# Split the first modulation weights: scale half first, the shift added as a row

**Profiler page.** The page is one execution under the profiler, slowest core; times in us unless marked ns, Lnnn a source line. Parts: engine busy times, 40 slices in busy tenths (PEclk is TensorE's granted clock), DMA queues, the critical chain, the costliest instruction groups (busy, mean ns, idle before and its releaser), DMA issues.

```text
span 472.5 us, 5543 instructions; the slowest of 8 cores (464.1 to 472.5 us)
## 1 busy us (share of the span) xinstructions
PE 402.9 (85%) x2107; PEld 307.3 (65%) x2107; DVE 331.5 (70%) x484; ACT 253.8 (54%) x348; POOL 90.0 (19%) x73
## 2 busy tenths in 40 slices
PE   0483699999999999987999876689596999998984
PEld 0360488678876767865777775556375888886853
DVE  0482557996899999209899915773674988987884
ACT  3871445768520302179666436562544868776671
POOL 1001300000366660447688000000000000000000
PEclk9988599999999999999899998879888999999988
DMA  8999815746026745547440499229956599999951
GB/s 211 331 337 313 283 29 171 199 51 116 20 90 202 260 162 162 194 156 263 144 150 2 141 313 328 108 91 322 344 157 245 198 331 337 339 313 344 322 216 44
DMA packets 24568, 98.53 MB, mean 209 GB/s; under 512 B 1899, under 2 KB 6102, under 8 KB 18398
## 3 DMA queue, kind: packets, MB, share of 16 engines
q1 hardware_dynamic: 24542, 98.19, 64.0%
HBM read 96.09 MB, written 2.10 MB: 208 GB/s over the span
## 4 chain that ended last, share of the span: by engine, by line
PE 65%; DMA 12%; DVE 10%; ACT 6%; issue 4%; SPq 1%; DVEq 0%; ACTq 0%
PE pp L889 17%; PE pp L891 16%; PE pp L890 16%; DMA region<-in_w_ffn_down 5%; PE pp L884 3%; DMA region<-in_w_ada 2%; DMA region<-in_x 2%; ACT rounded L447 2%; DMA region<-in_w_out 2%; DVE rounded L455 2%; PE pp L1038 2%; PE pp L1115 1%; PE pp L1131 1%; PE pp L1151 1%; DVE region L1561 1%
## 5 line engine op out<-in xcount | busy, mean ns | idle before, releaser
L889 PE MATMUL pp<-rounded,rounded 128*128 128x512 f32 (+2 forms) x404 | 164.6, 408 | 16.5 <-DVE rounded L1609 4.2
L455 DVE TENSOR_TENSOR rounded<-region,rounded 128x1024 fp32r<-128x1024 f32 (+1 forms) x110 | 132.6, 1252 | 37.2 <-ACT rounded L447 36.9
L891 PE MATMUL pp<-rounded,rounded 128*128 128x512 f32 (+2 forms) x404 | 158.2, 391 | 0.0
L890 PE MATMUL pp<-rounded,rounded 128*128 128x512 f32 (+2 forms) x404 | 158.1, 391 | 0.0
L447 ACT ACTIVATE rounded<-region 128x1024 fp32r<-128x1024 f32 (+1 forms) x118 | 115.7, 1023 | 63.2 <-PE pp L891 28.7
L889 PEld LDWEIGHTS pp<-rounded,rounded 128*128 128x128 f32 x404 | 78.3, 194 | 45.9 <-issue 18.9
L890 PEld LDWEIGHTS pp<-rounded,rounded 128*128 128x128 f32 x404 | 78.6, 195 | 15.7 <-issue 1.4
L891 PEld LDWEIGHTS pp<-rounded,rounded 128*128 128x128 f32 x404 | 78.0, 193 | 16.0
L884 PE MATMUL pp<-ident,region 128*128 128x128 f32 x178 | 30.0, 325 | 18.8 <-ACT region L795 6.3
L884 PEld LDWEIGHTS pp<-ident,region 128*128 128x128 f32 x178 | 24.8, 168 | 27.0 <-issue 9.6
L1460 DVE TENSOR_SCALAR_CACHE_REDUCE region<-region,ss 128x1024 bf16<-128x1024 f32 x32 | 40.9, 1278 | 1.1
(11 more groups left out here) (234 smaller groups left out, 480.1 us busy)
## 6 DMA issues: line engine op xcount, KB each, us to landing
region<-in_w_ada SPq DMA_DIRECT2D x24, 1024.0 KB, 11.8
region<-in_w_in SPq DMA_DIRECT2D x17, 1024.0 KB, 5.6
region<-in_w_gate_up SPq DMA_DIRECT2D x16, 1024.0 KB, 8.1
region<-in_w_ffn_down SPq DMA_DIRECT2D x11, 1024.0 KB, 12.2
region<-in_w_gate_up SPq DMA_DIRECT2D x8, 768.0 KB, 7.9
region<-in_x SPq DMA_DIRECT2D x9, 512.0 KB, 9.6
region<-in_w_out SPq DMA_DIRECT2D x4, 1024.0 KB, 9.9
region<-in_w_branch_rec SPq DMA_DIRECT2D x2, 1024.0 KB, 8.9
```

What stands on the lines that cost most here:

```text
L455: engine.tensor_tensor(p["lo"], p["raw"], p["hi"].bitcast(F32), ALU.subtract).then_inc(lo_dve if name == "dve" else lo_pool, 1)
L889: pe.matmul(out, ah, bh, start=start, stop=False)
L890: pe.matmul(out, ah, bl, start=False, stop=False)
L891: return pe.matmul(out, al, bh, start=False, stop=stop)
```

**Timings so far.**

| | before |
|---|---|
| median of 3 runs, us | 474.94 |
| profiled execution, us | 474.26 |
| its span on the slowest core, us | 472.5 |
| busy TensorE / VectorE / ScalarE / GpSimd, us | 402.9 / 331.5 / 253.8 / 90.0 |
| chain that ended last, by engine | PE 65%, DMA 12%, DVE 10%, ACT 6%, issue 4% |
| DMA, GB/s, mean of the span | 208 |

**Reference program.**

```python
mod = (c_act @ w_ada[layer] + b_ada[layer])[:, None, :]
sh1, sc1, g1, sh2, sc2, g2 = jnp.split(mod, 6, axis=-1)
h = rmsnorm(x, norm1_w[layer]) * (1.0 + sc1) + sh1
proj = h @ w_in[layer]
cq, k, v, ki, wi, rq, rf, ri, rg, gates = jnp.split(proj, IN_POINTS, axis=-1)
cq = rmsnorm(cq, q_norm_w[layer])
q = (cq @ w_uq[layer]).reshape(B, S, N_ATTN_HEADS, ATTN_HEAD_DIM)
qi = (cq @ w_uq_idx[layer]).reshape(B, S, N_IDX_HEADS, IDX_HEAD_DIM)
```

**Modification.** The eight chunks of the first modulation weights become eight of the same size by halves: four with the scale columns, loaded first, and four with the shift columns, loaded after the first weights and the key and value weights. The scale alone releases the scaling of the first weights (now 392 columns, own part too). Index keys and own tile are multiplied together from unmodulated x; the modulated copy of the own tile and its split go. The sums of the shift half, its columns, and its products with the weights stand between the index key products and halves of the key and value products; for the own tile the shift comes as a row added by a matmul with ones, for the keys as a column as before. The log bounds are computed earlier, and the modulation of x for later stages is spread differently. The buffers move accordingly (not shown). The core of the diff:

```diff
-    for k in range(KD):
-        chunk(("ada1", k), ("A2", "A3", "A0", "A1", "C0", "S0", "S1", "A0")[k], (1, 2 * D), rows_of(w_ada, k, 1, 0, 2 * D), summed=(rows_summed, k + 1))
+    def ada_pair(part, q, slot):
+        src = w_ada[2 * q * P:(2 * q + 2) * P, (1 - part) * D:(2 - part) * D].rearrange("(k p) c -> p k c", p=P)
+        chunk(("ada1", part, q), slot, (2, D), src, summed=(rows_summed, 4 * part + q + 1))
+
+    for q in range(4):
+        ada_pair(0, q, ("A2", "A3", "A0", "A1")[q])
+    for q in range(2):
+        chunk(("first", q), f"R{q}", (4, W_FIRST), rows_of(T["w_first"], 4 * q, 4, 0, W_FIRST), [2 * W_FIRST] * 2, FIRST_RING, ("scaled",))
+    splits = 0
+    tenant["R0"] = tenant["R1"] = (shift_full, 1)
+    chunk("kv", "A1", (KD, 2 * P), rows_of(w_in, 0, KD, C_K, 2 * P), summed=(shift_full, 2))
+    for q, slot in enumerate(("X0", "X1", "X2", "A0")):
+        tenant.setdefault(slot, (tr_full, 16))
+        ada_pair(1, q, slot)
+    chunk("uq", "X1", (4, 512), T["w_both_uq"].rearrange("(k p) c -> p k c", p=P), [SLOT])
     tenant["C0"] = (shift_full, 3)
...
-        load(*[("ada1", k) for k in range(4)])
+        load(*[("ada1", 0, q) for q in range(4)])
         sp.dma_start(valid[:, :], T["tile_valid"]).then_inc(valid_loaded, 16)
-        load(*[("ada1", k) for k in range(4, 7)], ("first", 0), ("ada1", 7), ("first", 1), "kv", "uq")
-        sp.wait_ge(rows_summed, 7)
+        load(("first", 0), ("first", 1))
+        sp.wait_ge(tr_full, 16)
         sp.dma_start(lbr, T["lb_logits"].rearrange("(o l) c -> o l c", o=1).broadcast_to([P, 2, RW])).then_inc(lb_loaded, 16)
-        sp.dma_start(mask_wide.bitcast(I32), T["level_masks"].rearrange("p (u t) -> p u t", u=8)).then_inc(lb_loaded, 16)
+        load("kv", *[("ada1", 1, q) for q in range(4)], "uq")
+        sp.wait_ge(start_full, 2)
...
+        act.wait_ge(rows_summed, 4)
         act.activation(mod_rows, bank[7], ACT.Copy).then_inc(rows_kept, 1)
-        own_rounded(0)
-        first_hi(2)
-        own_rounded(1)
-        first_hi(3)
+        act.wait_ge(mod_ready, 1)
+        for q in range(2):
+            act.wait_ge(slot_full[chunks[("first", q)]["slot"]], chunks[("first", q)]["full"])
+            for k in range(4 * q, 4 * q + 4):
+                first_weights_hi(k)
...
+        act.wait_ge(rows_summed, 8)
+        act.activation(mod_rows, bank[7], ACT.Copy).then_inc(rows_kept, 1)
+        act.activation(rstd[:, 16:17], ones[:, 0:1], ACT.Sqrt)
+        act.wait_ge(shift_full, 1)
...
+        for pair in range(NIH // 2):
+            relu(2 * pair)
+            relu(2 * pair + 1)
+            modulate(pair + 2)
+            if pair in (1, 2):
+                split_hi(act, RF[pair + 1])
...
-        def sum_rows(k):
-            c = chunks[("ada1", k)]
+        def sum_rows(part, q):
+            c = chunks[("ada1", part, q)]
             pe.wait_ge(slot_full[c["slot"]], c["full"])
-            for s in range(4):
-                last = pe.matmul(bank[7][32 * s:32 * s + 32, :], c_wide[:, k, :], c["dst"][:, 0, s * HALF:(s + 1) * HALF], start=k == 0, stop=k == KD - 1)
+            for y in range(2):
+                for hf in range(2):
+                    s = 2 * y + hf
+                    last = pe.matmul(bank[7][32 * s:32 * s + 32, :], c_wide[:, 2 * q + y, :], c["dst"][:, y, hf * HALF:(hf + 1) * HALF], start=q == 0, stop=q == 3)
             last.then_inc(rows_summed, 1)
+
+        def columns(part, out):
+            pe.wait_ge(rows_kept, part + 1)
+            for j in range(4):
+                last = pe.matmul(out.rearrange("p (s j) -> p s j", j=4)[:, :, j], mod_rows[:, j * P:(j + 1) * P],
+                                 ident[:, :].rearrange("p (s i) -> p s i", i=32)[:, :, 0], start=True, stop=True)
+            last.then_inc(cols_full, 1)
 
         turn_x(range(0, 12))
         pe.wait_ge(wide_ready, 1)
-        sum_rows(0)
-        sum_rows(1)
+        sum_rows(0, 0)
+        sum_rows(0, 1)
         turn_x(range(12, 16))
-        for k in range(2, KD):
-            sum_rows(k)
-
+        sum_rows(0, 2)
+        sum_rows(0, 3)
         pe.wait_ge(consts_ready, 2)
         pe.wait_ge(brow_ready, 1)
-        pe.wait_ge(rows_kept, 1)
-        for j in range(4):
-            last = pe.matmul(bank[6][:, 0:16].rearrange("p (s j) -> p s j", j=4)[:, :, j], mod_rows[:, j * P:(j + 1) * P],
-                             ident[:, :].rearrange("p (s i) -> p s i", i=32)[:, :, 0], start=True, stop=True)
-        last.then_inc(cols_full, 1)
+        columns(0, bank[6][:, 0:16])
 
         def sum_shift(columns, rows_of_k):
             for k in range(KD):
@@ -939,63 +926,67 @@
                 last = pe.matmul(bank[7][32 * s:32 * s + 32, columns], s_wide[:, k, :], rows_of_k(k), start=k < 4, stop=k >= 4)
             last.then_inc(shift_full, 1)
 
-        pe.wait_ge(wide_ready, 2)
-        for q in range(2):
-            c = chunks[("first", q)]
-            pe.wait_ge(slot_full[c["slot"]], c["full"])
-        sum_shift(slice(0, P), lambda k: first_weights(k)[0][:, SPLIT:])
-
+        pe.wait_ge(x_lo_ready, 16)
         own = slice(OWN * P, SEQ)
-        for k in range(KD):
-            _, hi, lo = first_weights(k)
-            pe.wait_ge(lo_pool, k // 2 + 1)
-            pe.wait_ge(own_lo_ready, k // 4 + 1)
-            last = product(bank[6][:, 0:SPLIT], own_hi[:, k, :], own_lo[:, k, :], hi[:, 0:SPLIT], lo[:, 0:SPLIT], k == 0, k == KD - 1)
-        last.then_inc(tile_done, 1)
-        pe.wait_ge(slot_full[chunks["kv"]["slot"]], chunks["kv"]["full"])
-        sum_shift(slice(P, 3 * P), lambda k: kv_weights(k)[0])
-
-        pe.wait_ge(slot_full[chunks["uq"]["slot"]], chunks["uq"]["full"])
-        w_uq = shaped(pieces[chunks["uq"]["pieces"][0]]["raw"], (4, 512))
         for k in range(KD):
             _, hi, lo = first_weights(k)
             pe.wait_ge(scaled_lo, k + 1)
             for hf in range(2):
                 cols = slice(hf * HALF, (hf + 1) * HALF)
-                last = product(bank[4 + hf], hi[:, SPLIT:], lo[:, SPLIT:], h_hi[:, k, cols], h_lo[:, k, cols], k == 0, k == KD - 1)
+                product(bank[4 + hf], hi[:, W_OWN:], lo[:, W_OWN:], h_hi[:, k, cols], h_lo[:, k, cols], k == 0, k == KD - 1)
+            last = product(bank[6][:, 0:W_OWN], h_hi[:, k, own], h_lo[:, k, own], hi[:, 0:W_OWN], lo[:, 0:W_OWN], k == 0, False)
             if k % 2:
                 last.then_inc(ring_used, 1)
-            if k == 1:
-                pe.wait_ge(rows_kept, 2)
-                for j in range(3):
-                    last = pe.matmul(bank[7][:, j:j + 1], shift_rows[:, j * P:(j + 1) * P], ones[:, 0:1], start=True, stop=True)
-                last.then_inc(shift_full, 1)
-            if k == 4:
-                pe.wait_ge(cqn_ready, 1)
-                pe.wait_ge(shift_ready, 1)
-                for m in range(2):
-                    last = pe.transpose(bank[7][:, m * P:(m + 1) * P], cqn[:, m * P:(m + 1) * P], ident[:, :])
-                last.then_inc(cqt_full, 1)
-            if k == 6:
-                pe.wait_ge(cq_step, 3)
-                for m in range(4):
-                    for i in range(2):
-                        last = pe.matmul(bank[6][:, m * P:(m + 1) * P], w_uq[:, i, m * P:(m + 1) * P], cqT[:, i, :], start=i == 0, stop=i == 1)
-                last.then_inc(qi_full, 1)
-        for m in range(4):
-            for i in range(2):
-                last = pe.matmul(bank[7][:, m * P:(m + 1) * P], w_uq[:, 2 + i, m * P:(m + 1) * P], cqT[:, i, :], start=i == 0, stop=i == 1)
-        last.then_inc(ring_used, 1)
-
...
+            if k in (4, 6, 7):
+                sum_rows(1, (4, 6, 7).index(k))
+
+        def keys_values(i):
+            k, part = divmod(i, 2)
             _, hi, lo = kv_weights(k)
             pe.wait_ge(scaled_lo, KD + k + 1)
-            for part in range(2):
-                c = slice(part * P, (part + 1) * P)
-                for hf in range(2):
-                    cols = slice(hf * HALF, (hf + 1) * HALF)
-                    last = product(bank[2 * part + hf], hi[:, c], lo[:, c], h_hi[:, k, cols], h_lo[:, k, cols], k == 0, k == KD - 1)
-            last.then_inc(keys_used, 1)
+            c = slice(part * P, (part + 1) * P)
+            for hf in range(2):
+                cols = slice(hf * HALF, (hf + 1) * HALF)
+                last = product(bank[2 * part + hf], hi[:, c], lo[:, c], h_hi[:, k, cols], h_lo[:, k, cols], k == 0, k == KD - 1)
+            if part:
+                last.then_inc(keys_used, 1)
+
+        keys_values(0)
+        sum_rows(1, 3)
+        keys_values(1)
+        columns(1, bank[7][:, 0:16])
+        keys_values(2)
+        pe.wait_ge(wide_ready, 2)
+        sum_shift(slice(0, W_FIRST), lambda k: first_weights(k)[0])
+        keys_values(3)
+        pe.wait_ge(rows_kept, 3)
+        pe.matmul(bank[6][:, 0:W_OWN], ones[:, :], shift_rows[:, 0:W_OWN], start=False, stop=True).then_inc(tile_done, 1)
+        sum_shift(slice(0, 2 * P), lambda k: kv_weights(k)[0])
+        keys_values(4)
```

(191 more changed lines are left out.)

83 lines of the change are left out of this document (12 added, 71 removed).

**Forecast.** The prediction took TensorE as the limit once its products start: 14.5 us from the earlier start, less 6.8 of moved work and 0.7 of waiting, is 7 us gained. It forecast 468 us, range 462 to 473.

**Effect.** Run time went down by 0.9%.

The kernel now takes 470.69 us (median; 474.85 us before), a ratio of 0.991 with a 95% interval from 0.989 to 0.993: 4.2 us faster. The profiled execution took 470.01 us. Some executions were disturbed (485.5 us for this kernel, 491.5 us for the one before); ratios leave those out.

A forecast was written before the change was run, and what follows sets the result against it.

The forecast's parts named there:

- The start: TensorE's first product for the own tile: after only 4 MB of weights it starts near 41.3 us instead of 55.78, gaining 14.5 us.
- the columns: In the chain before TensorE's first product, after the copy of the rows: 1.85 us, ending at 39.4 us.
- the copy and the modulation with the rounding: Before TensorE's first product: copy of the rows about 0.6 us; modulation, rounding and rest of first weights about 1.9.
- The moved work: Behind TensorE's start: four shift sums 3.7 us, second columns about 1, shift row about 1.6, its addition 0.5; 6.8 us paid.
- the second columns: Behind TensorE's start, the second set of columns, for the shift half: about 1 us.
- the addition: Behind TensorE's start, the shift row added to the own tile: 0.5 us.
- The waiting: Longer serial chain from shift to index queries, filled only by halves of key and value products: another 0.7 us of waiting.
- The end: Later stages: nothing seen that would eat the 7 us gain, since stages up to the last loads follow the products.
- The rival, VectorE holding TensorE back by all of the 7 us: VectorE gets sums of x, rests and index scores in one shorter stretch: 475 us; no chance of its own given.

**Why the prediction was right in its range, and what it mis-sized.**

The main cause of the measured 4.2 us: TensorE's first product starts 15.4 us earlier (40.42 us instead of 55.78), because only the 4 MB of scale weights stand ahead of it, and TensorE needs 11.1 us more from there to the same point, the turning of the values (68.44 against 57.38 us). These are the slowest cores; by medians of the eight cores it is 14.1 us earlier and 10.8 us more. With the shift half loaded first again, the start moved 19.2 us later and the time from 0.991 to 1.031 of the kernel before, 19 us. Of the 11.1 us, 6.7 are work moved behind the start, 2.2 are longer waits, and some 2 are interruptions, clock and a rest.

- The start. The prediction took the last scale sums to follow the last transposes of x, and the chain from there as 6.3 us; it said 41.3 us. Measured: 40.42 us, 0.9 us earlier, of which 0.5 us is x itself, done earlier in this execution (34.52 against 35.04 us). The step held, though two terms missed and partly cancelled: the columns took 1.04 us at granted clock 1.00, where the prediction took over the 1.85 us of the kernel before, measured at 0.50; the copy and the modulation with the rounding took about 0.5 us longer than forecast.
- The moved work. Predicted from single operations: 6.8 us for shift sums, columns, shift row and its addition. Measured: 6.68 us, no term off by more than 0.3 us. The step held; the terms of 1 us for the second columns and 0.5 us for the addition, given without a row, measured 0.79 and 0.45. That work added there is paid for in full was shown by doing each shift sum four times: 10.3 us more in TensorE's stream made the time 481.24 us, 1.015 of the kernel before instead of 0.991 to 0.993, some 11 us more, while TensorE's waits stayed as long as they were. The reverse is less certain: with three of the four sums left out TensorE's stream was 1.7 to 2.5 us shorter, and the time only 0.5 to 1.3 us, within the noise.
- The waiting. The prediction put 0.7 us on "the longer serial chain from the shift to the index queries, with only halves of key and value products to fill it". This step failed, in place and in size. TensorE did not wait in that chain at all. It waited at the ReLU of the index scores, 3.2 us where the kernel before waited 1.0: 2.2 us more, because VectorE formed a sum of x only after the queries' split, and ScalarE stood waiting to modulate it. With that sum moved into VectorE's idle time, and its modulation and rest moved up behind it, the waits were 0.7 us and the time 465.20 us, 0.986 of before.
- What the sum left out. 11.06 - 6.68 - 2.2 leaves about 2.2 us. Index scores apart, TensorE's products are interrupted at ten places instead of five, at about 0.2 us each (below), an estimate of 1.0 us. The half clock at the start lasted 5.10 us instead of 4.40, some 0.35 us of work lost; this belongs to these two cores and not to the change, since over the eight cores it lasted 2.7 to 5.9 us after and 3.2 to 7.2 us before. About 0.8 us stays unaccounted.
- The end. The prediction saw nothing later that would eat the gain. That held to within about 1 us: from the turning of the values to the end the slowest cores took 359.3 and 359.4 us, and the medians of the eight cores are 358.4 and 357.3 us.
- The rival, VectorE holding TensorE back by all of the 7 us, was right in kind: it took 2.2 of them. But its reason, too much work in a shorter stretch, was not: the order of the same work was enough to free most of the 3.2 us.

So the forecast of 468 us missed by 2.7 us: 7 us of gain were forecast, 4.2 came. The stretch from TensorE's start to the turning of the values cost 11.1 us more than before and not 7.5, and a start 0.9 us better than forecast hid part of that, which is in part luck.

**What to carry to other kernels.**

Work that is added to an engine without slack is paid for in full, as doing each shift sum four times showed: an early start is worth only the difference. When a change moves the start of the limiting engine, follow the helpers' order too: VectorE had idle time nearly 12 us earlier for the one operation that held up the scores. And a forecast made of busy times should add something for each interruption and each new meeting of two engines. When a difference of a microsecond or two is read from a trace, all eight cores should be read: one slowest core gave 66.42 us for a stretch that seven others did in 65.0 to 65.2.

**What the runs showed of the hardware that was not expected.**

A shift sum that interrupts a stream of products costs more than its own time, and costs less in one block: a shift sum took 0.99 us alone and 3.57 us for four in a row. TensorE's timeline of the kernel after, around one shift sum:

```profile
51.33 0.29 PE L873 MATMUL pp<-rounded,rounded 128*128 128x264 f32 x1
51.45 0.28 PE L874 MATMUL pp<-rounded,rounded 128*128 128x264 f32 x1
51.67 1.07 PE L902 MATMUL pp<-region 128*32 128x512 f32 x8
52.66 0.50 PE L872 MATMUL pp<-rounded,rounded 128*128 128x512 f32 x1
53.00 0.39 PE L873 MATMUL pp<-rounded,rounded 128*128 128x512 f32 x1
53.23 0.39 PE L874 MATMUL pp<-rounded,rounded 128*128 128x512 f32 x1
```

From start to start, a product of 264 columns takes 0.12 us and the last one before the sum 0.22; a product of 512 columns takes 0.23 us and the first one after the sum 0.34. That is 0.2 us on top of the sum's 0.99, counted from its start to the next product's. Behind the columns, the turning of the queries' low rank and the query products only the next product is longer, by about 0.1 us (0.31 or 0.32 instead of 0.23).

The first products ran at the lower clock in both kernels, after a stretch in which TensorE had little to do. In the kernel after, the granted clock was 1.00 while the columns ran, 37.2 to 38.3 us, and 0.58 on average from there to 40.4 us, where TensorE had nothing to do. In the kernel before, it was 0.59 on average from 42.0 to 47.8 us, where TensorE was busy 1.07 us, and 0.50 from there to 55.7 us. How long the first products then ran at the lower clock differed between the cores of one execution, from 2.7 to 5.9 us in the kernel after. By stretches, the kernel after (busy time of PE, PEld, DVE, ACT, POOL, then granted clock, DMA share, GB/s):

```profile
40.40:45.50 5.10, 5.08 (x14) 4.13 (x15) 5.07 (x10) 2.72 (x6) 0.00 (x0) 0.50 0.98 226
45.50:80.00 34.50, 34.50 (x217) 24.70 (x216) 14.84 (x27) 14.54 (x25) 0.96 (x1) 1.00 0.77 236
```

At the granted clock 0.50 (1.2 GHz) products of 512 columns followed each other by 0.43 us, at 1.00 (2.4 GHz) by 0.23. The Trainium skill, TensorE: Matmul & The Clock Gate, "Wait — 56ns, not 53.3ns?", gives 426.7 ns and 215.7 ns from start to start for matmuls of that size, back to back. The trace agrees with the first; for the second it shows 0.23, and the measurement decides.
